# Sigmoids as a hyperbolic tangent of half the logit in a hybrid attention layer, with gates and branch outputs in one ring of PSUM banks

## The diff under test

Every sigmoid becomes (1 + tanh(x/2)) / 2. ScalarE does one Tanh where it did Exp, Ln, Exp; VectorE adds the 1 in the multiply that it did anyway. The factor 1/2 is folded away: GLA's reciprocal root mean square is halved (Ln of four times its argument), the merged mix is left doubled, the residual is doubled with it, and LayerNorm's epsilon is multiplied by 4. The four `z` products follow the fourth `mg` tile, their softplus follow the fourth gate, and all decays follow the eighth. `my` moves from ring H to ring A. GLA gate 0 moves behind rstd 2 and 3.

```diff
 # plan_psum
         for kind, c in gate_order('mg', 'my', 4):
-            T.ring((kind, g, c), 'A' if kind == 'mg' else 'H', A if kind == 'mg' else H)
-            if kind == 'my' and c % 2 == 0:
-                T.ring(('z', g, c // 2), 'H', H)
+            T.ring((kind, g, c), 'A', A)
+            if (kind, c) == ('mg', 3):
+                for h in range(4):
+                    T.ring(('z', g, h), 'H', H)
 # TensorE: gates, z, branch tiles
                         gate_tile('mg', g, c)
                         if i < 2:
                             spread_sums(3, i)
-                        continue
-                    branch_tile('my', g, c)
-                    if c % 2 == 0:
-                        h = c // 2
-                        claim('z', g, h)
-                        pe.wait_ge(*T.done('alr', g))
-                        e.matmul(T[('z', g, h)], WA2[0:17, h * P:(h + 1) * P], A17[0:17, :], ...)
+                        if c == 3:
+                            pe.wait_ge(*T.done('alr', g))
+                            for h in range(4):
+                                claim('z', g, h)
+                                e.matmul(T[('z', g, h)], WA2[0:17, h * P:(h + 1) * P], A17[0:17, :], ...)
+                    else:
+                        branch_tile('my', g, c)
 # ScalarE
-            def rstd(key, nfeat, ready, t=1):
+            def rstd(key, nfeat, ready, t=1, times=1.0):
                 act.wait_ge(*T.full(*key))
-                e.activation(TMP[:, t, :], T[key], AF.Ln, bias=RMS_EPS, scale=1.0 / nfeat)...
+                e.activation(TMP[:, t, :], T[key], AF.Ln, bias=RMS_EPS * times, scale=times / nfeat)...
-            def gate(kind, g, c, t, col, ready):
+            def gate(kind, g, c, t, col):
                 act.wait_ge(*T.full(kind, g, c))
-                e.activation(t, T[(kind, g, c)], AF.Exp, bias=NBG[:, col:col + 1], scale=-1.0)...
-                act.wait_ge(*T.done(kind, g, c))
-                sigmoid_tail(t, ready)
+                e.activation(t, T[(kind, g, c)], AF.Tanh, bias=HBG[:, col:col + 1], scale=0.5)...
             def mla_gates(g):
                 for c in range(8):
-                    act.wait_ge(q_rope, 4 * g + 4)
-                    if c >= 2:
-                        act.wait_ge(*T.done('my', g, c - 2))
-                    gate('mg', g, c, TMP[:, 2 + c % 2, :], 8 + c, m_gate)
-                    if c % 2 == 0:
-                        softplus(c // 2, g)
+                    if c >= 4:
+                        act.wait_ge(*T.done('my', g, c - 4))
                     else:
-                        decays(c // 2, g)
+                        act.wait_ge(o_ready, 4 * g + 3)
+                        act.wait_ge(q_rope, 4 * g + 4)
+                    gate('mg', g, c, mla_gate_slot(c), 8 + c)
+                    if c == 3:
+                        for h in range(4):
+                            softplus(h, g)
+                for h in range(4):
+                    if h < 2:
+                        act.wait_ge(*T.done('my', g, 4 + h))
+                    decays(h, g)
 # gla_chunks
-                    n = act.step(e.activation(t, T[('r', g, c)], AF.Exp, scale=-1.0))
-                    act.wait_step(n)
-                    sigmoid_tail(t, r_sig)
+                    e.activation(r_slot(c), T[('r', g, c)], AF.Tanh, scale=0.5).then_inc(r_sig, 1)
 # order at the end of GLA
-                gla_gate(g, 0)
                 gla_rstd(g, 2)
                 gla_rstd(g, 3)
-                for c in range(1, 8):
+                for c in range(8):
                     gla_gate(g, c)
 # VectorE
-                    e.tensor_tensor(AR[:, 28 + c, :], T[('my', g, c)], TMP[:, 2 + c % 2, :], ALU.mult)...
-                    if c % 2 == 0:
-                        log_decay(g, c // 2)
+                    e.scalar_tensor_tensor(AR[:, 28 + c, :], mla_gate_slot(c), 1.0, T[('my', g, c)], ALU.add, ALU.mult)...
+                    if c < 4:
+                        log_decay(g, c)
-                        e.tensor_tensor(r_slot(c), r_slot(c), T[('r', g, c)], ALU.mult)...
+                        e.scalar_tensor_tensor(r_slot(c), r_slot(c), 1.0, T[('r', g, c)], ALU.add, ALU.mult)...
-                    e.tensor_tensor(t, T[('gy', g, c)], t, ALU.mult)...
+                    e.scalar_tensor_tensor(t, t, 1.0, T[('gy', g, c)], ALU.add, ALU.mult)...
-                    e.scalar_tensor_tensor(R32[:, c, :], R32[:, c, :], ALPHA, T[('wo', g, c)], ALU.mult, ALU.add)...
+                    e.scalar_tensor_tensor(R32[:, c, :], R32[:, c, :], 2.0 * ALPHA, T[('wo', g, c)], ALU.mult, ALU.add)...
```

More of the change, by code:

```diff
@@ L282, in build_program @@
         A17 = sb("A17", [17, 512], F32)
-        NBG = sb("NBG", [P, 16], F32)
+        HBG = sb("HBG", [P, 16], F32)
         LST = sb("LST", [P, 4, 16], F32)
@@ L316, in build_program @@
         rsum, sum_split, o_ready = sem("recip_sum_ready"), sem("sum_upper_part_ready"), sem("attention_out_ready")
-        m_gate, merged, g_gate = sem("mla_gate_ready"), sem("merged_ready"), sem("gla_gate_ready")
+        merged = sem("merged_ready")
         z_soft, logsig = sem("softplus_ready"), sem("log_sigmoid_ready")
@@ L363, in h_slot, with mla_gate_slot @@
             return TMP[:, 4 + c, :] if c < 4 else XIN[:, c - 4, :]
+        def mla_gate_slot(c):
+            return XIN[:, c % 4, :] if c % 4 < 2 else TMP[:, c % 4, :]
         def r_slot(c):
@@ L572, in pe_program @@
                             spread_sums(3, i)
-                        continue
-                    branch_tile('my', g, c)
-                    if c % 2 == 0:
-                        h = c // 2
-                        claim('z', g, h)
-                        pe.wait_ge(*T.done('alr', g))
-                        e.matmul(T[('z', g, h)], WA2[0:17, h * P:(h + 1) * P], A17[0:17, :], start=True, stop=True).then_inc(T.fills('z', g, h), 1)
+                        if c == 3:
+                            pe.wait_ge(*T.done('alr', g))
+                            for h in range(4):
+                                claim('z', g, h)
+                                e.matmul(T[('z', g, h)], WA2[0:17, h * P:(h + 1) * P], A17[0:17, :], start=True, stop=True).then_inc(T.fills('z', g, h), 1)
+                    else:
+                        branch_tile('my', g, c)
                 for pair in range(2):
@@ L698, in copy_out @@
                 e.activation(out, T[key], AF.Copy).then_inc(T.empties(*key), 1)
-            def rstd(key, nfeat, ready, t=1):
+            def rstd(key, nfeat, ready, t=1, times=1.0):
                 act.wait_ge(*T.full(*key))
-                e.activation(TMP[:, t, :], T[key], AF.Ln, bias=RMS_EPS, scale=1.0 / nfeat).then_inc(T.empties(*key), 1)
+                e.activation(TMP[:, t, :], T[key], AF.Ln, bias=RMS_EPS * times, scale=times / nfeat).then_inc(T.empties(*key), 1)
                 act.wait_ge(*T.done(*key))
@@ L726, in log_sum_of @@
                     e.activation(TMP[:, 0:2, :], TMP[:, 0:2, :], AF.Exp, scale=-1.0).then_inc(rsum, 1)
-            def sigmoid_tail(t, ready):
-                n = act.step(e.activation(t, t, AF.Ln, bias=1.0, scale=1.0))
-                act.wait_step(n)
-                e.activation(t, t, AF.Exp, scale=-1.0).then_inc(ready, 1)
-            def gate(kind, g, c, t, col, ready):
+            def gate(kind, g, c, t, col):
                 act.wait_ge(*T.full(kind, g, c))
-                e.activation(t, T[(kind, g, c)], AF.Exp, bias=NBG[:, col:col + 1], scale=-1.0).then_inc(T.empties(kind, g, c), 1)
-                act.wait_ge(*T.done(kind, g, c))
-                sigmoid_tail(t, ready)
+                e.activation(t, T[(kind, g, c)], AF.Tanh, bias=HBG[:, col:col + 1], scale=0.5).then_inc(T.empties(kind, g, c), 1)
             def mla_gates(g):
                 for c in range(8):
-                    act.wait_ge(q_rope, 4 * g + 4)
-                    if c >= 2:
-                        act.wait_ge(*T.done('my', g, c - 2))
-                    gate('mg', g, c, TMP[:, 2 + c % 2, :], 8 + c, m_gate)
-                    if c % 2 == 0:
-                        softplus(c // 2, g)
-                    else:
-                        decays(c // 2, g)
+                    if c >= 4:
+                        act.wait_ge(*T.done('my', g, c - 4))
+                    else:
+                        act.wait_ge(o_ready, 4 * g + 3)
[8 more added lines that the diff above has]
+                    decays(h, g)
             def gla_gate(g, c):
@@ L757, in gla_gate @@
                     act.wait_ge(e_kept, g + 1)
-                gate('gg', g, c, gate_slot(c), c, g_gate)
+                gate('gg', g, c, gate_slot(c), c)
             def gla_rstd(g, h):
                 act.wait_ge(*(T.done('go', g, h - 2, 1) if h >= 2 else (log_sum, 4 * g + 4)))
-                rstd(('gstat', g, h), 256, g_rstd, h % 2)
+                rstd(('gstat', g, h), 256, g_rstd, h % 2, 4.0)
             def gla_prepare(g, pair):
@@ L775, in gla_chunks @@
```

(21 more changed lines are left out.)

## The program it belongs to

```python
h = layer_norm(x, ln_in_g, ln_in_b)
q_g, k_g, v_g, r_g, a_lr, q_lat, kv_lat, gate_logits = split(h @ w_in)
log_a = log_sigmoid(a_lr @ w_gla_a2 + b_gla_a2) / 16.0        # decay logits "z"
o_gla = rms_norm(gla_chunked(q_g * HK**-0.5, k_g, v_g, log_a), gla_norm_g)
y_gla = (o_gla * silu(r_g)) @ w_o_gla                          # silu(r) = r * sigmoid(r)
y_mla = merge_heads(mla_causal_attention(...)) @ w_o_mla
g_gla, g_mla = split(sigmoid(gate_logits + b_gate))
mix = (g_gla * y_gla + g_mla * y_mla) @ w_out
h = layer_norm(alpha * h + mix, ln1_g, ln1_b)                  # alpha = 2 ** 0.25
ff = square(relu(h @ w_ff1)) @ w_ff2
h = layer_norm(alpha * h + ff, ln2_g, ln2_b)
```

## Baseline

| | before |
|---|---|
| time, median of 3 | 1582.93 us |
| the profiled execution's own time | 1581.24 us |
| its span, slowest core | 1579.4 us |
| spans of the 8 cores | 1570.9 to 1579.4 us |
| mean granted TensorE clock, by core | 0.970 to 0.974 |
| TensorE busy | 1394.0 us (88%) |
| ScalarE busy | 778.1 us (49%) |
| VectorE busy | 714.8 us (45%) |
| longest chain of waits, by engine | TensorE 73%, ScalarE 10%, VectorE 9%, issue 6%, DMA 1% |
| ScalarE table loads | 2, both at the start |

### Its profile

How to read it: one execution, slowest core, us unless ns; L and a number is a source line. 1 busy time by engine, 2 the same in 40 slices (tenths; PEclk the granted TensorE clock), 3 DMA queues, 4 the chain that set the end, 5 groups by cost and what they waited for, 6 DMA issues and landing times.

```text
span 1579.4 us, 21013 instructions; the slowest of 8 cores (1570.9 to 1579.4 us)
## 1 busy us (share of the span) xinstructions
PE 1394.0 (88%) x6804; PEld 595.2 (38%) x6804; DVE 714.8 (45%) x1140; ACT 778.1 (49%) x1224; POOL 81.0 (5%) x156
## 2 busy tenths in 40 slices
PE   2969988999989987998999998799899999988995
PEld 1324433444323443444422344344442234433442
DVE  6544554442653445533444344643354233545234
ACT  2337666133466673413356668341336657756033
POOL 0000000000000000000000000000000000000000
PEclk9989999999999999999999999999999999999998
DMA  7616758897743758788572375978857117565871
GB/s 172 116 32 110 131 94 167 135 153 153 129 122 70 126 103 155 141 154 165 82 151 54 57 134 104 171 129 153 168 83 143 29 37 127 111 119 96 151 135 54
DMA packets 38283, 186.25 MB, mean 118 GB/s; under 512 B 4753, under 2 KB 4881, under 8 KB 21282
## 3 DMA queue, kind: packets, MB, share of 16 engines
q0 software_dynamic: 21888, 152.18, 57.3%
q1 hardware_dynamic: 15954, 32.42, 6.8%
q10 hardware_dynamic: 336, 0.30, 0.1%
HBM read 321.60 MB, written 15.47 MB: 213 GB/s over the span
## 4 chain that ended last, share of the span: by engine, by line
PE 73%; ACT 10%; DVE 9%; issue 6%; DMA 1%; DVEq 0%; ACTq 0%; POOLq 0%
PE psb L390 49%; PE psb L551 4%; PE psb L598 3%; PE psb L520 3%; PE psb L400 2%; PE psb L523 2%; ACT Sbf L790 1%; ACT AR L874 1%; PE psb L562 1%; DVE Sst L1018 1%; PE psb L532 1%; DVE xin L970 1%; ACT R L833 1%; DMA ws<-wstream 1%; PE psb L449 1%
## 5 line engine op out<-in xcount | busy, mean ns | idle before, releaser
L390 PE MATMUL psb<-Rb,ws 128*128 128x512 bf16 x2176 | 501.3, 384 | 23.3 <-ACT TMP L736 10.2
L390 PE MATMUL psb<-AR,ws 128*128 128x512 bf16 x2048 | 465.4, 382 | 29.5 <-DVE R L1232 10.2
L390 PEld LDWEIGHTS psb<-Rb,ws 128*128 128x128 bf16 x2176 | 210.5, 99 | 290.5 <-issue 59.5
L390 PEld LDWEIGHTS psb<-AR,ws 128*128 128x128 bf16 x2048 | 199.1, 98 | 284.0 <-issue 54.4
L874 ACT ACTIVATE AR<-psb 128x1024 bf16<-128x1024 f32 (+3 forms) x160 | 141.8, 895 | 95.7 <-PE psb L523 94.7
L901 ACT ACTIVATE TMP<-psb 128x512 f32<-128x512 f32 x128 | 73.6, 595 | 222.0 <-PE psb L390 218.2
L1249 POOL DMA_DIRECT2D ws<-wstream x152 | 80.8, 532 | 1446.7 <-PE psb L390 1292.9
L1218 DVE TENSOR_TENSOR AR<-TMP 128x512 bf16<-128x512 f32 x128 | 86.0, 689 | 112.9 <-ACT TMP L901 112.6
L819 ACT ACTIVATE AR<-R 128x512 bf16<-128x512 f32 x64 | 40.4, 631 | 159.2 <-DVE R L1232 80.4
L551 PE MATMUL psb<-AR,V 128*128 128x512 bf16 (+3 forms) x320 | 87.8, 357 | 31.9 <-DVE AR L1152 13.3
L520 PE MATMUL psb<-AR,KT 128*128 128x512 bf16 (+3 forms) x320 | 87.8, 357 | 3.3 <-DVE TMP L1140 3.2
(11 more groups left out here) (142 smaller groups left out, 1406.1 us busy)
## 6 DMA issues: line engine op xcount, KB each, us to landing
ws<-wstream POOLq DMA_DIRECT2D x132, 1024.0 KB, 9.7
AR<-x SPq DMA_DIRECT2D x16, 512.0 KB, 13.0
out<-TMP SPq DMA_DIRECT2D x32, 256.0 KB, 4.0
ws<-wstream POOLq DMA_DIRECT2D x8, 768.0 KB, 8.4
R<-h_spill SPq DMA_DIRECT2D x24, 256.0 KB, 4.9
ws<-wstream POOLq DMA_DIRECT2D x8, 512.0 KB, 5.1
ws<-wstream POOLq DMA_DIRECT2D x4, 800.0 KB, 9.4
h_spill<-TMP SPq DMA_DIRECT2D x12, 256.0 KB, 7.4
```

The source lines that it names most:

```text
L390: ins = e.matmul(T[key][0:m, :], wv[:, kc, col0:col0 + m], rhs[kc], start=(kc == 0), stop=(kc == n - 1))
```

## On the chip

Slower: a run takes 3.9% more time than it did.

The changed kernel took 1645.37 us (median of 4 runs, 1636.21 to 1654.21) against 1581.28 us: ratio 1.0389, 95% interval 1.0304 to 1.0473, slower. In two of the four runs, the profiled one among them, some cores ran at a granted clock of 0.93 where the others had 0.95, and such runs and cores, of every kernel, are left out of all that follows. The other two runs took 1636.21 and 1636.63 us (1636.4, 3.5% more than before). The readings are of core 7 (1635.1 us; before 1579.4).

The account below looks back on a forecast made before the run. The prediction took TensorE to set the pace where the change acts. Its terms, 4 x (5.7 + 1 + 2.3 + 1.3 - 0.8) = 38 us, added to 1582.9 gave 1621, rounded to 1620 us; range 1600 to 1640.

Parts of the forecast that it names:

- the three places: Where time was to be added: MLA stage (5.7 and 1 us a group), GLA gates (2.3), LayerNorm's Ln (1.3).
- A stall of 5.7 us a group ahead of gate tile 6: MLA stage: TensorE wants gate tile 5's bank (counting from one) after about 13 us, free at 18.5; 5.7 us a group.
- About 1 us more a group for a clock that drops after idling: MLA stage: TensorE's clock drops after idling in the stall, about 1 us more a group.
- GLA gates: 2.3 us a group: GLA gates: both rstds and two loads come before gate 0 frees its bank; TensorE stalls 2.3 us a group more.
- LayerNorm: 1.3 us a group for a load behind its wait: LayerNorm: its Ln needs a table load behind its wait, 1.3 us on the path, counted in each group.
- 0.8 us a group back in the GLA chunks from the shorter r: GLA chunk stages: may lose 0.8 of their 1.7 us of idle time and its like, subtracted in each group.
- The other side, that ScalarE's shorter work fills idle time: Chunks and ahead of gates: shorter chains remove idle time, about 3 us a group, 1570 us; chance of faster 0.13.

## Review

### Why the prediction was right or wrong

Forecast were 1620 us with a range of 1600 to 1640; the measured median of 1645 us lies above it, and the two runs of 1636.4 us, which the rest goes by, lie in its upper end. The direction and the three places were right, the size was not: the forecast added up 38 us, and on core 7 it was 55.7.

**The step that failed is the clock.** The forecast gave half clock 1 us a group, in one stage: 4 us. TensorE was busy 20.1 us longer with the same matmuls (1414.1 us against 1394.0), 12.1 us of it in the MLA stage and 4.8 in that of the GLA gates. Its added idle time was forecast nearly right, 34 us (stalls of 5.7, 2.3 and 1.3 us a group less 0.8 in the chunks) against 35.6, but partly by luck: the chunks gave nothing back and the three waits grew by 40.5 us in place of 37.2, while 3.6 us of older idle time in the MLA stage went. By stretch, over the four groups:

| | forecast, us | measured, us |
|---|---|---|
| MLA stage | 26.8 | 31.9 |
| GLA chunks | -3.2 | 0.7 |
| GLA gates | 9.2 | 16.3 |
| output projection, LayerNorm, MLP | 5.2 | 6.1 |
| all else | 0 | 0.7 |
| sum | 38.0 | 55.7 |

**The main cause of the longer time is the MLA gate stage, and it acts through a wait and through the clock.** It grew by 31.9 us of the 55.7 on one core. With this stage alone put back as it was, and all the rest changed, the kernel took 1606.5 us in place of 1636.4. In the changed kernel the branch outputs share the gates' four banks, so TensorE's gate tile 6 needs the bank of gate tile 4. ScalarE reads that tile only behind the softplus of all four heads (0 to 3), and softplus 3 waits for VectorE's decay step of head 2, which stands behind the multiply of branch tile 2. TensorE waited 5.8 us a group for it, 23.3 us in all. With VectorE's decay step moved ahead of the multiply, nothing else, the wait fell to 9.7 us and the kernel took 1619 to 1623 us.

Point by point:

- *A stall of 5.7 us a group ahead of gate tile 6.* Right: 5.8, with luck. The forecast had the bank free 18.5 us after the attention output and TensorE there after 13, which makes 5.5, and its own steps add up to 18.0 and not 18.5. In the second group it was 19.9 and 14.3 us. The forecast counted a ScalarE chain from the attention output; the trace shows that the chain runs through the branch tiles' multiplies, so it starts anew with each of them. The two counts happened to agree.
- *About 1 us more a group for a clock that drops after idling.* This is the term that failed: TensorE's busy time in the stage grew by 3.0 us a group. The forecast knew only the drop after the wait and took the stretch before it, full-speed before the change, to stay so. In fact the granted clock was 0.67 to 0.79 in the 8 us behind the attention output (1.00 before), with TensorE busy all the time: the four float32 products with 17 rows that give the decay logits had been put into one run, and the clock fell to half 2.6 to 4.3 us after its start. With the four products spread among the tiles it was 1.00 there and the kernel took 1625.8 us, 10.6 us less. The second drop, in the wait, was there too (0.75 over 13 us of the third group).
- *GLA gates: 2.3 us a group, since both rstds (the reciprocal root mean squares of heads 2 and 3) and two table loads come ahead of gate 0.* Right in mechanism, too small: the wait grew by 3.05 us, the stretch by 4.1, 16.3 us in all. Of that, 1.2 us a group is the same work at a lower clock (0.83 against 0.90 to 1.00), for which the sum had nothing. With gate 0 again ahead of the rstds the wait fell by 1.5 us a group and the one run of it took 1624.2 us.
- *LayerNorm: 1.3 us a group for a load behind its wait.* The wait grew by 1.25. The load begins 0.08 us after VectorE's result and Ln follows it at once, so TensorE waits out all of it. How much of it reached the time is less clear: the stretch from there to the second LayerNorm grew by 3.0 and 1.3 us in two groups and by 0.1 and 0.0 in the other two. The Trainium skill, in "ScalarE: Activation LUTs", section "What ACT_TABLE_LOAD costs", gives about 1283 ns for the load and a drain of about 1380 ns with it. The load agrees with the rows here (1283 ns each). The drain isn't seen: the wait grew by the load alone.
- *0.8 us a group back in the GLA chunks from the shorter r.* Wrong: 0.0 to 0.3 us more. One Tanh in place of three activations left the pace of the chunks as it was, although TensorE's waits for the state copies fell from 12.0 to 10.5 us. A chunk goes by key-value product, state update, state copy and next product, and the sigmoid isn't in that chain. With both gate stages put back and r the only Tanh left, the kernel still took 1592.9 us, 0.6% more than before: r gains nothing, and its return to Ln costs a load at the GLA gates.
- *The other side, that ScalarE's shorter work fills idle time.* No stretch became shorter: 77 us of ScalarE's work went, and none of it shows in the time, while ScalarE's order and loads were what TensorE waited for.

The Trainium skill, in the same page's section "Table sets: the hidden batching unit", puts exp and tanh into one set and exp and ln into another and advises to batch the calls by set. The trace agrees on the sets: the Exp of softplus 0 follows four Tanh with no load, and its Ln has one. The change follows that advice with its four softplus in a row. What it cost here: the grouping is what put gate 4 behind four softplus and the four products into one run, and with the stage ungrouped and its ring put back the kernel took 30 us less. The share of the grouping alone was not measured.

What isn't settled: a few us of clock around LayerNorm, and why the LayerNorm-to-LayerNorm stretch grew by 4.3 us in two groups and not at all in the other two, though each had the load. In the second group the clock was 0.67 in place of 0.77 in the 15 us behind the first LayerNorm's variance, and 0.97 in place of 0.95 in the last 66 us, so about as much came back there; the traces do not say why.

### What to carry to other kernels

Here 77 us of work taken from an engine that wasn't the limit were worth nothing; what it had to do before it freed the next bank, in program order, decided. Before tiles are moved into one ring, write down for each tile whose bank it takes, and everything that the reader of that bank has to finish first, on every engine. Grouping by activation table and grouping small matmuls both had a price here, a wait and a lower clock: look at the granted clock in windows, not only at busy time.

### What the runs showed of the hardware

The granted clock of TensorE fell to half while it was 100% busy. In the third group four float32 products of 17 rows (eight matmuls) began at 911.6 us; the granted clock was 1.00 until 914, 0.60 in the next microsecond and 0.50 until 921, and full again from there, after 6.8 us. They ran behind full bf16 tiles and in front of others, with no gap. In all four groups the fall came 2.6 to 4.3 us after the run of products began. The same products one at a time between full tiles left it at 1.00 (8 us windows in all four groups).

A table load of 1283 ns cost ScalarE its own length and no more: between two activations that follow each other at once (softplus 3 ends at 525.21 us, load from 525.22, gate 4 from 526.52), and behind a wait, at LayerNorm, where TensorE's wait grew by 1.25 us. There ScalarE had been idle for 2.54 us before the load began: the load stood behind the wait of its activation and wasn't hidden in that idle time.
